# Expert weights stored and transferred by pairs: rows of 16 KB in place of two transfers with rows of 8 KB

## The edit

In DRAM the expert weights are rearranged ahead of the launch, so that for each of the 128 partitions the two experts of a pair lie side by side: a row of 2 x 8 KB for each matrix kind. In the ring a pair's 48 KB per partition go from (gate, up, down) of one expert and then the other to both gates, both ups, both downs. A refill of one kind for a pair is one transfer of 2 MB (`load_two`). Where only one of the two is loaded, or the two at different times, half a row is read (`load_one`), 8 KB as before. The first pairs of a layer are loaded in a changed order, so that the ring's space is taken in the order in which it comes free. TensorE's waits (`arrived`) count one completion for a pair's refill.

```diff
@@ -174,10 +174,18 @@
         ahead_gate = v(lnp[:, :], c=KC, f=DE)
         wout = v(wbig, c=KC, d=D)
 
-        def expert(w):
-
-            gu = w[:, 0:2 * KC * DE].rearrange("p (m c f) -> p c m f", m=2, c=KC)
-            return gu, w[:, 2 * KC * DE:SLOT].rearrange("p (c d) -> p c d", c=DE // P)
+        MAT = KC * DE
+        GATE, UP, DOWN = range(3)
+
+        def stored_at(k, m, e):
+            at = k * 2 * SLOT + (2 * m + e) * MAT
+            return ring[:, at:at + MAT]
+
+        def kept_at(m):
+            return keep[:, m * MAT:(m + 1) * MAT]
+
+        def by_chunk(m, w):
+            return v(w, c=DE // P, d=D) if m == DOWN else v(w, c=KC, f=DE)
 
 
         at = [0]
@@ -354,35 +362,18 @@
             for i, w in enumerate((g, u)):
                 sp.dma_start(dst[:, i * KC * DE:(i + 1) * KC * DE], w.rearrange("(p c) f -> p (c f)", c=KC)).then_inc(s, 16)
 
-        def load_down(sp, dst, d, s):
-            sp.dma_start(dst[:, 2 * KC * DE:SLOT], d.rearrange("(p c) n -> p (c n)", c=DE // P)).then_inc(s, 16)
-
-        def one(w, L, e):
-            return w[L, bass.ds(e, 1)].rearrange("a k n -> (a k) n")
-
-        def expert_gate(sp, L, k, e, dst=None):
-            sp.dma_start(slot[k][:, 0:KC * DE] if dst is None else dst, one(e_gate, L, e).rearrange("(p c) f -> p (c f)", c=KC))\
-              .then_inc(sem[f"ga{k // 2}_in{L}"], 16)
-
-        def expert_up(sp, L, k, e):
-            sp.dma_start(slot[k][:, KC * DE:2 * KC * DE], one(e_up, L, e).rearrange("(p c) f -> p (c f)", c=KC))\
-              .then_inc(sem[f"up{k // 2}_in{L}"], 16)
-
-        def expert_gate_up(sp, L, k, e):
-            expert_gate(sp, L, k, e)
-            expert_up(sp, L, k, e)
-
-        def expert_down(sp, L, k, e):
-            load_down(sp, slot[k], one(e_down, L, e), sem[f"dn{k // 2}_in{L}"])
-
-        def load_ahead(sp, L, k):
-            expert_gate(sp, L, k, NSLOT + k)
-            expert_up(sp, L, k, k)
-            expert_down(sp, L, k, k)
-
-        def load_expert(sp, L, k, e):
-            expert_gate_up(sp, L, k, e)
-            expert_down(sp, L, k, e)
+        WEIGHTS, ARRIVED = (e_gate, e_up, e_down), ("ga", "up", "dn")
+
+        def one_expert(m, L, e):
+            return WEIGHTS[m][L, e // 2, :, e % 2 * MAT:(e % 2 + 1) * MAT]
+
+        def load_one(sp, L, m, k, half, e, dst=None):
+            sp.dma_start(stored_at(k, m, half) if dst is None else dst, one_expert(m, L, e)).then_inc(sem[f"{ARRIVED[m]}{k}_in{L}"], 16)
+
+        def load_two(sp, L, m, k, pair):
+            at = k * 2 * SLOT + 2 * m * MAT
+            sp.dma_start(ring[:, at:at + 2 * MAT], WEIGHTS[m][L, bass.ds(pair, 1)].rearrange("a p n -> (a p) n"))\
+              .then_inc(sem[f"{ARRIVED[m]}{k}_in{L}"], 16)
 
         def pass_groups(eng):
 
@@ -393,23 +384,30 @@
 
             n_rounds = pass_groups(sp) * (GP // NPAIR)
 
-            def refill(i, kept=(), kept_gate=()):
+            def refill(i, special=None):
                 for j in range(NPAIR):
-                    mine = [k for k in (2 * j, 2 * j + 1) if k not in kept]
+                    pair = ((i + 1) * NPAIR + j) % (NE // 2)
+                    alone = special if j == NPAIR - 1 else None
                     sp.wait_ge(sem[f"gu_pe{L}"], (i * NPAIR + j) * 4 + 2)
-                    for k in (k for k in mine if k not in kept_gate):
-                        expert_gate(sp, L, k, ((i + 1) * NSLOT + k) % NE)
+                    if alone == "ahead":
+                        load_one(sp, L, GATE, j, 1, 2 * pair + 1)
+                    elif alone is None:
+                        load_two(sp, L, GATE, j, pair)
                     sp.wait_ge(sem[f"gu_pe{L}"], (i * NPAIR + j) * 4 + 4)
-                    for k in mine:
-                        expert_up(sp, L, k, ((i + 1) * NSLOT + k) % NE)
+                    if alone == "kept":
+                        load_one(sp, L, UP, j, 0, 2 * pair)
+                    else:
+                        load_two(sp, L, UP, j, pair)
                     sp.wait_ge(sem[f"down_pe{L}"], (i * NPAIR + j + 1) * 2)
-                    for k in mine:
-                        expert_down(sp, L, k, ((i + 1) * NSLOT + k) % NE)
-
-            refill(0, (), (AHEAD,))
+                    if alone == "kept":
+                        load_one(sp, L, DOWN, j, 0, 2 * pair)
+                    else:
+                        load_two(sp, L, DOWN, j, pair)
+
+            refill(0, "ahead")
             with sp.Fori(1, KEPT_ROUND - 1) as i:
                 refill(i)
-            refill(KEPT_ROUND - 1, (NSLOT - 1,), (NSLOT - 2,))
+            refill(KEPT_ROUND - 1, "kept")
             with sp.Fori(KEPT_ROUND, n_rounds - 1) as i:
                 refill(i)
             sp.wait_ge(sem[f"down_pe{L}"], n_rounds * 4 - 2)
@@ -420,19 +418,21 @@
             sp.wait_ge(sem["pv_pe"], (BOTH["pv_pe"], BOTH["pv_pe"] + len(UNITS[1]))[L])
             load_gate_up(sp, shared_up, s_gate[L], s_up[L], sem["shared_in"])
             sp.dma_start(mcon, moe_const).then_inc(sem["moec_in"], 16)
-            expert_gate_up(sp, L, 3, 3)
+            load_one(sp, L, UP, 1, 1, 3)
+            load_one(sp, L, DOWN, 1, 0, 2)
             if L == 0:
-                expert_down(sp, L, 3, 3)
+                load_one(sp, L, DOWN, 1, 1, 3)
             sp.wait_ge(sem["out_pe"], BOTH["out_pe"] * (L + 1))
             if L:
-                expert_down(sp, L, 3, 3)
-            load_gate_up(sp, keep, e_gate[L, KEPT], e_up[L, KEPT], sem["keep_gu_in"])
-            load_down(sp, keep, e_down[L, KEPT], sem["keep_dn_in"])
+                load_one(sp, L, DOWN, 1, 1, 3)
+            for m in (GATE, UP):
+                sp.dma_start(kept_at(m), one_expert(m, L, KEPT)).then_inc(sem["keep_gu_in"], 16)
+            sp.dma_start(kept_at(DOWN), one_expert(DOWN, L, KEPT)).then_inc(sem["keep_dn_in"], 16)
             sp.wait_ge(sem["lnmix_dve"], TC * (L + 1))
-            expert_gate(sp, L, AHEAD, AHEAD, lnp[:, :])
+            load_one(sp, L, GATE, 1, 0, AHEAD, lnp[:, :])
             sp.wait_ge(sem[f"xlo_dve{L}"], 3)
             sp.wait_ge(sem["xt_pe"], 4 * (2 + 2 * L))
-            sp.dma_start(xn[:, :], e_gate[L, KEPT - 1].rearrange("(p c) f -> p (c f)", c=KC)).then_inc(sem["keep_gu_in"], 16)
+            sp.dma_start(xn[:, :], one_expert(GATE, L, KEPT - 1)).then_inc(sem["keep_gu_in"], 16)
             sp.wait_ge(sem["sgu_pe"], TC * (L + 1))
             sp.dma_start(shared_down, s_down[L].rearrange("(p c) n -> p (c n)", c=DE // P)).then_inc(sem["shdown_in"], 16)
             sp.wait_ge(sem["groups_dve"], L + 1)
@@ -477,9 +477,13 @@
 
             sp.wait_ge(sem["proj_pe0"], 8)
             sp.wait_ge(sem["gates_pe"], 1)
-            for k in range(2):
-                load_expert(sp, 0, k, k)
-            load_ahead(sp, 0, AHEAD)
+            load_two(sp, 0, GATE, 0, 0)
+            load_one(sp, 0, UP, 0, 0, 0)
+            load_one(sp, 0, UP, 0, 1, 1)
+            load_two(sp, 0, DOWN, 0, 0)
+            load_one(sp, 0, GATE, 1, 0, NSLOT + AHEAD)
+            load_one(sp, 0, GATE, 1, 1, 3)
+            load_one(sp, 0, UP, 1, 0, 2)
             mixture_loads(sp, 0)
             n_groups = pass_groups(sp)
             sp.wait_ge(sem["down_pe0"], n_groups * GE - 2)
@@ -498,12 +502,16 @@
             norm_loads(sp, "mix", ln_mix_g, ln_mix_b, 1)
 
             sp.wait_ge(sem["fill_pe"], 16)
-            load_ahead(sp, 1, AHEAD)
+            load_one(sp, 1, GATE, 1, 0, NSLOT + AHEAD)
+            load_one(sp, 1, GATE, 1, 1, 3)
+            load_one(sp, 1, UP, 1, 0, 2)
             sp.wait_ge(sem["fill_pe"], 26)
-            load_expert(sp, 1, 1, 1)
+            load_one(sp, 1, UP, 0, 1, 1)
+            load_two(sp, 1, DOWN, 0, 0)
             sp.wait_ge(sem["fill_pe"], FILLS)
             sp.wait_ge(sem["ptr_pe"], BOTH["ptr_pe"] + 6)
-            load_expert(sp, 1, 0, 0)
+            load_two(sp, 1, GATE, 0, 0)
+            load_one(sp, 1, UP, 0, 0, 0)
             mixture_loads(sp, 1)
             orows = out[0].rearrange("(t p) d -> p t d", p=P)
             for tc in range(TC):
@@ -844,20 +852,21 @@
 
             return isinstance(i, int) and i == KEPT_GROUP and j == GP - 1
 
-        def missing(i, j, beyond):
-
-            return int((beyond and j % NPAIR == 1) or kept(i, j))
+        FIRST = dict(ga=(16, 48), up=(32, 32), dn=(16, 32))
+
+        def arrived(pe, L, part, i, j, beyond=False):
+
+            k, turn = j % NPAIR, i * (GP // NPAIR) + j // NPAIR
+            skipped = 16 if part == "ga" and k and (beyond or kept(i, j)) else 0
+            pe.wait_ge(sem[f"{part}{k}_in{L}"], turn * 16 + FIRST[part][k] - skipped)
 
         def pe_gate_up(pe, L, i, j, beyond):
 
-            p, turn = i * GP + j, i * (GP // NPAIR) + j // NPAIR
-            stored = [slot[j % NPAIR * 2 + e] for e in range(2)]
+            p = i * GP + j
             if kept(i, j):
-                stored[1] = keep
                 pe.wait_ge(sem["keep_gu_in"], BOTH["keep_gu_in"] * (L + 1))
```

(24 more changed lines are left out.)

## The computation

```python
for layer in range(DEPTH):                       # DEPTH = 2
    h = _swa_nsa_mixer(...) if layer % 2 == 0 else _mla_mixer(...)
    x = _layer_norm(DEEPNORM_ALPHA * x + h, ln_mix_g[layer], ln_mix_b[layer])
    f = _moe(x, router_w[layer], router_bias[layer], expert_w_gate[layer], expert_w_up[layer],
             expert_w_down[layer], shared_w_gate[layer], shared_w_up[layer], shared_w_down[layer])
    x = _layer_norm(DEEPNORM_ALPHA * x + f, ln_ffn_g[layer], ln_ffn_b[layer])

# in _moe: tokens sorted by expert, then for each block of rows of one expert e
    xb = xf[tok]
    h = jax.nn.silu(xb @ w_gate[e]) * (xb @ w_up[e])
    return acc.at[tok].add((h @ w_down[e]) * w[:, None]), None
```

## Baseline

| | before |
|---|---|
| Time, median of 3 runs | 1248.89 us |
| Span of the profiled execution | 1244.6 us |
| TensorE (PE) busy | 1186.4 us, 95% of the span |
| VectorE (DVE) busy | 363.4 us, 29% |
| ScalarE (ACT) busy | 257.2 us, 21% |
| Queue of the weight transfers | 68752 packets, 443.71 MB |
| Refills of the ring: up, down, gate | 126, 126 and 122 transfers of 1024 KB |

### One profiled run, no edit

The page is one execution under the profiler, slowest core; times in us unless marked ns, Lnnn a source line. Parts: engine busy times, 40 slices in busy tenths (PEclk is TensorE's granted clock), DMA queues, the critical chain, the costliest instruction groups (busy, mean ns, idle before and its releaser), DMA issues.

```text
span 1244.6 us, 20258 instructions
## 1 busy us (share of the span) xinstructions
PE 1186.4 (95%) x8235; PEld 676.0 (54%) x8235; DVE 363.4 (29%) x746; ACT 257.2 (21%) x548; POOL 12.1 (1%) x22
## 2 busy tenths in 40 slices
PE   8999899999999999999889999999999999999995
PEld 4555465655656454546445655564655555555542
DVE  0576651221222121212133457121212212111213
ACT  1333321211211111111114532111211111111110
POOL 0000000000000000000000000000000000000000
PEclk9999999999999999999989999999999999999998
DMA  9635479999999999999991538899999999999995
GB/s 349 160 140 233 173 281 398 418 418 419 419 419 419 420 420 419 419 418 419 419 404 46 203 118 342 347 419 419 419 419 418 419 420 420 419 420 418 419 420 205
DMA packets 68827, 444.81 MB, mean 357 GB/s; under 512 B 7696, under 2 KB 12176, under 8 KB 18448
## 3 DMA queue, kind: packets, MB, share of 16 engines
q1 hardware_dynamic: 68752, 443.71, 87.7%
HBM read 442.63 MB, written 1.05 MB: 356 GB/s over the span
## 4 chain that ended last, share of the span: by engine, by line
PE 78%; DMA 16%; DVE 3%; issue 1%; ACT 1%; SPq 0%; POOL 0%; DVEq 0%
PE psum L886 29%; DMA ring<-in_expert_w_up 16%; PE psum L908 14%; PE psum L825 5%; PE psum L1016 4%; PE psum L950 4%; PE psum L710 3%; PE psum L602 2%; PE psum L1159 2%; PE psum L746 2%; PE psum L921 2%; PE psum L724 1%; PE psum L655 1%; PE psum L777 1%; PE psum L645 1%; PE psum L665 1%
## 5 line engine op out<-in xcount | busy, mean ns | idle before, releaser
L886 PE MATMUL psum<-ring,arena 128*64 128x256 f32 x3968 | 449.8, 380 | 21.7 <-DMA ring<-in_expert_w_up 14.2
L886 PEld LDWEIGHTS psum<-ring,arena 128*64 128x64 f32 x3968 | 294.1, 137 | 189.5 <-issue 27.9
L908 PE MATMUL psum<-ring,room 128*64 128x512 f32 x1008 | 233.8, 598 | 0.9 <-ACT room L1350 0.9
L1871 DVE TENSOR_TENSOR y_low<-psum,y_high 128x1024 fp32r<-128x1024 f32 x62 | 75.9, 1225 | 366.0 <-ACT y_high L1328 366.0
L908 PEld LDWEIGHTS psum<-ring,room 128*64 128x64 f32 x1008 | 68.9, 136 | 132.9 <-issue 110.9
L1862 DVE SCALAR_TENSOR_TENSOR room<-room,arena,psum 128x256 f32<-128x256 f32 x64 | 30.8, 481 | 319.3 <-PE psum L886 319.3
L1328 ACT CAST y_high<-psum 128x1024 fp32r<-128x1024 f32 x62 | 62.8, 1013 | 249.4 <-PE psum L908 234.5
L1350 ACT COPY room<-psum 128x256 f32<-128x256 f32 x64 | 23.9, 373 | 258.7 <-PE psum L921 258.7
L825 PE MATMUL psum<-onehot,x_high 128*128 128x256 f32 x256 | 65.9, 298 | 0.0
L825 PE MATMUL psum<-onehot,x_low 128*128 128x256 f32 x256 | 63.0, 283 | 0.0
L950 PE MATMUL psum<-y_high,spread 32*128 32x512 f32 x496 | 62.8, 496 | 0.0
(11 more groups left out here) (251 smaller groups left out, 911.7 us busy)
## 6 DMA issues: line engine op xcount, KB each, us to landing
ring<-in_expert_w_up SPq DMA_DIRECT2D x126, 1024.0 KB, 19.0
ring<-in_expert_w_down SPq DMA_DIRECT2D x126, 1024.0 KB, 16.4
ring<-in_expert_w_gate SPq DMA_DIRECT2D x122, 1024.0 KB, 17.5
ring<-in_swa_nsa_w_in SPq DMA_DIRECT2D x2, 2096.0 KB, 18.0
ring<-in_swa_nsa_w_in SPq DMA_DIRECT2D x8, 512.0 KB, 8.4
room<-in_swa_nsa_w_out SPq DMA_DIRECT2D x2, 2048.0 KB, 8.0
room<-in_mla_w_out SPq DMA_DIRECT2D x1, 4096.0 KB, 23.7
ring<-in_mla_w_in SPq DMA_DIRECT2D x1, 2688.0 KB, 18.3
```

The source lines that it names most:

```text
L886: mm = pe.matmul(BANK[2 + m][CAP * e:CAP * e + CAP, 0:DE], xg[:, c, 2 * j + e, :], w, start=c == 0, stop=c == KC - 1)
L908: mm = pe.matmul(PS[0][CAP * e:CAP * e + CAP, half * 512:(half + 1) * 512], ht[:, c, CAP * e:CAP * e + CAP], expert(stored[e])[1][:, c, ha ...
L1871: V.tensor_tensor(ylo, PS[0][:, :], yhi.bitcast(F32), ALU.subtract).then_inc(sem[f"yd_dve{L}"], 1)
```

## Timing with the edit

Change in run time: -1.2%.

The changed kernel takes 1232.89 us (median of 4 runs, 1231.87 to 1234.96) where the kernel before takes 1248.82 us (median of 4): a ratio of 0.9878, 95% interval 0.986 to 0.9896. The profiled executions differ by 1244.6 - 1230.7 = 13.9 us.

The account below looks back on a forecast made before the run. The expert stream through full DMA engines was taken to bound the kernel; 0.6% more rate over 805 us gave 5 us, taken as 4 us, hence 1245.0 us, between 1236 and 1251 us, with chance 0.48 for faster.

Parts of the forecast that it names:

- the stream of experts sets the pace: Both mixtures, 230 to 620 and 810 to 1225 us: full DMA engines at 419 GB/s set the time, not TensorE.
- 805 us of the two streams: The mixtures' full-engine stretches, about 390 + 415 us; one per cent of rate there moves the end by 8 us.
- only the rows' length counts, not the number of transfers: Expert refills: merging delays no start and SyncE's issues are off the path; 16 KB rows against two of 8 KB decide.
- The cost of a row: Expert stream: estimated fixed 3.8 ns a row, from 414 and 419 GB/s; 16 KB rows give 421.6 GB/s, 5 us.
- The doubt about long rows: Second layer's weights: long rows ran at 419 and 414 GB/s; at 414, 10 us lost, ending at 1259 us; slower 0.18.
- 21.5 us of recorded waits: TensorE's waits for up weights, 14.2 us, and gate weights, 7.3 us, over the run: all faster transfers could give.

## Looking back

### Why the forecast had the direction right and the size too small

**The main cause.** A refill's row (the contiguous piece that one partition receives) costs each DMA engine some 8 to 10 ns beside its bytes, and rows of 16 KB need half as many as rows of 8 KB. In a stream that keeps all 16 engines full this raised the rate from 419 to 426 GB/s, and the two mixtures, each from its first gather to its last up matmuls, fell from 897.8 to 885.4 us. Four kernels that vary the row and the transfer apart from each other show that the row decides:

| kernel | refill of a pair | rate in the stream, GB/s | both mixtures in the trace, us | kernel, median us |
|---|---|---|---|---|
| before | two of 1 MB, 8 KB rows | 419 | 897.8 | 1248.76 |
| changed | one of 2 MB, 16 KB rows | 426 | 885.4 | 1232.89 |
| long rows, not merged | two of 1 MB, 16 KB rows | 426 | 885.8 | 1236.41 |
| merged, rows cut in DRAM | one of 2 MB, 8 KB rows | 419 | 898.6 | 1247.99 |
| merged, rows cut in the ring | one of 2 MB, 8 KB rows | 419 | 899.5 | 1248.9 |
| merged, rows cut in four in DRAM | one of 2 MB, 4 KB rows | 409 | 921.8 | 1269.97 |

**That the stream of experts sets the pace: right.** Every per cent of rate was to be worth about 8 us, over 805 us of the two streams. From 155.08 to 157.68 MB in 370 us the rate rose 1.68%, and 805 x (1 - 155.08 / 157.68) = 13.3 us; the two mixtures lost 12.4 us. The other way, rows of 4 KB moved 151.22 MB, the same sum gives 20.5 us more, and the mixtures took 24.0 us more.

**That only the rows' length counts, not the number of transfers: right.** With merged transfers and rows still of 8 KB, cut in DRAM, the ratio to the kernel before was 0.9993 (0.9981 to 1.0004), and the rate rose by 0.07%; with 16 KB rows in two transfers it rose by 1.6%.

**The cost of a row: the step that failed.** The forecast took 3.8 ns, from the 414 GB/s of the attention's 4 KB rows from 8 to 26 us, and so 0.6% of rate, 5 us, cut to 4 us. In the experts' own stream the rows cost more. Over 16 engines, with 2 MB transfers in 370 us, 151.22 MB make 160.35 ns for a 4 KB row, 155.19 MB make 312.5 ns for 8 KB and 157.68 MB make 615.1 ns for 16 KB. So a row costs 2 x 160.35 - 312.5 = 8.2 ns by the first pair and 2 x 312.5 - 615.1 = 9.9 ns by the second: more than twice the 3.8 ns, and as the two differ, a fixed cost per row is only nearly what the engines show. The yardstick failed because 4 KB rows ran at 409 GB/s in the stream and not at 414; with 409 the same sum gives a gain of about 1.2%, still short of the 1.68%. The rows at the start ran at 415 GB/s in the changed kernel and in the one with 4 KB rows too, so 414 was no chance reading; why they ran faster than the stream's was not tried. A difference of two nearly equal durations is a weak yardstick: 5 GB/s in one of them more than doubled the result.

In the Trainium skill, DMA: Bandwidth & Descriptors, the section "Why small descriptors are slow (HBM only)" puts a fixed overhead of about 3 cycles on each packet, beside a cycle for every 32 bytes. An estimate from that, with a row taken as one packet, 2 x (256 + 3) / (512 + 3), gives 0.6% for 16 KB rows; the 1.6% measured here for longer rows alone decides.

**The doubt about long rows: wrong.** The forecast shaded its sum because 16 and 21 KB rows of the second layer's weights ran at 419 and 414 GB/s. Those stretches of 5 and 6.5 us had small rows mixed in, and in the one at 414 GB/s the engines' share was only 0.97, so they were no evidence on a steady stream. In the experts' steady stream rows of 16 KB ran at 426 GB/s.

**That 21.5 us of recorded waits was all there was to win: not shown as a bound, and not reached.** The waits recorded ahead of matmuls fell by 10.3 us, less than the 12.4 us that the mixtures lost, so they record the loss in part. Ahead of the weight loads the waits for the same data fell from 35.9 to 20.0 us, more than the mixtures lost, so neither sum is the loss itself. What still faster transfers would give, no run shows.

**What lies outside the mixtures.** In the profiled executions 12.4 us of 13.9 us lie in the two mixtures and 0.9 us between them. That piece between took from 150.7 to 153.2 us in the six kernels, with no order by the length of the rows, so the 0.9 us are not shown to come from the change. The last 0.6 us were there long before the first transfer of an expert's weights, which is issued at 84 us: the first matmuls on the attention's weights began that much earlier. Their lines in the kernel before and in the kernel after (duration ns min/median/max, first and last start us):

```profile
L1016 PE MATMUL psum<-ring,room x128: 592/592/697, 9.0 to 78.7; 128*128 128x512 f32 x128
```

```profile
L1024 PE MATMUL psum<-ring,room x128: 592/592/697, 8.4 to 78.1; 128*128 128x512 f32 x128
```

The medians differ by 15.9 us (the ratio's interval spans 13 to 17.5 us), 2 us more than the profiled executions; nineteen executions of the kernel before spread from 1245.91 to 1251.21 us.

### What to carry to other kernels

Where a trace shows all DMA engines full for hundreds of microseconds and the compute waits at the end of it, count the rows: at 8 KB a row's cost of 9.9 ns beside its bytes is still 3% of its 312.5 ns, and laying out the data so that rows double returned half of that share. Merging transfers without longer rows returned 0.07% here, and cutting the row at either end undoes the gain, so source and target must both run on. Size such a cost in the stream that the change acts on, not in another stretch of the kernel.

### What the runs showed beside this

With refills in 4 KB rows SyncE itself is held up while it issues. Two lines of the queue's timeline in that kernel (start us, length us), then two of the changed kernel:

```profile
556.44 8.17 SPq L375 DMA_DIRECT2D ring<-in_expert_w_gate  x1
564.80 4.91 SPq L375 DMA_DIRECT2D ring<-in_expert_w_up  x1
```

```profile
584.05 0.33 SPq L375 DMA_DIRECT2D ring<-in_expert_w_gate  x1
587.70 0.33 SPq L375 DMA_DIRECT2D ring<-in_expert_w_up  x1
```

The issue of one transfer of 2 MB took 0.33 us with 128 rows of 16 KB and in these lines 8.17 and 4.91 us with 512 rows of 4 KB; with 256 rows of 8 KB, cut in DRAM, it took 0.37 us. The engines' share was 1.03 with 4 KB rows, so they didn't run dry for it; what holds the issue wasn't tried.

TensorE's mean clock in one piece of the first attention, from 94 to 106 us, was 0.86 of full speed in the kernels before and after, 0.72 with 8 KB rows cut in DRAM and with 4 KB rows, and 0.57 with 16 KB rows in two transfers, that is, the lower the mean, the more of the 12 us passed at 1.2 instead of 2.4 GHz. In the changed kernel and in the one at 0.57 the engine had just stood idle for about 1.1 us, waiting for VectorE, so that idle time doesn't tell the two apart, and why they differ is not shown. The mixtures of the kernel at 0.57 started 3.8 us later than those of the changed kernel, more than a quarter of the effect under study. So the table above compares the kernels by their mixtures, and not by their whole times alone.
